# One step of a hybrid diffusion backbone: the third projection ahead of its shift, and cached keys and values behind weights

### What does this kernel compute?

```python
sh1, sc1, ga1, sh2, sc2, ga2 = modulation(c, w_mod, b_mod)      # SiLU(c) @ w_mod + b_mod, six vectors of 2048
h = rms_norm(xs, g_attn_pre) * (1 + sc1) + sh1                  # 1024 latent tokens of a core
qa, ka, va, qb, kb, vb = project(h, w_in)                       # 8 heads A; 8 query and 2 key/value heads B
oa = neighbourhood_attention(qa, ka, va, cache_a_k, cache_a_v, rpb)
ob = attend(rope(norm(qb)), concat(cache_b_k, rope(norm(kb))), concat(cache_b_v, vb))
xs = xs + ga1 * rms_norm(concat(oa, ob) @ w_out)                # then the gated MLP; 1024 context tokens likewise
```

### What was edited?

The latent `vA0` also multiplies the scaled tokens only; its result is kept in f32 (`vf`), and GpSimd adds the shift's product with the weights (`v_bias`: the shift on all 128 rows, 16 matmuls) in `v_fix`. The shift comes in eight half blocks of 256 columns, behind the weights of the three projections, in two half slots at `WX_AT`; `kvB` takes that slot. The step "S", which held `kvB` back, is gone. Cached keys A (`ck_load`) are loaded ahead, cached values A (`cv_load`) and cached B (`cb_load`) after `v_fix`. Nine units of attention A run ahead of `kvB`. Attention B's length is given as 74.0 (was 106.0) and 21.2 (was 28.0), which spreads it over all of `kA1` and `vA1`. Evictions of keys, values and B's transposes move from ScalarE to VectorE.

```diff
-             ... ("kA0", s0), ("c", 0, 0, s2), ("c", 0, 1, WX_AT), ("c", 0, 2, E_AT), ("c", 0, 3, s2), ("vA0", WX_AT), ("kvB", s2), (2, 0), (2, 1), ("qB0", s0), ...
+             ... ("kA0", s0), ("vA0", s2),
+             *(("h", jb, k, WX_AT + 8 * k) for jb in range(4) for k in range(2)),
+             ("kvB", WX_AT), ("qB0", s0), (2, 0), ("qB1", s2), (2, 1), (2, 2), (2, 3), (3, 0), ("kA1", s0), ...
...
-    for i in range(8):
+    for i in range(16):
         b = i % 6
-        p.add("k1_mm", i, b, p.bank((b,), (("kf_a" if i % 2 else "kf_d", i),)))
-        p.add("k1_out", i, b)
-        if i in (2, 5):
-            mod_col(0, i // 3, 6, 7)
-    mod_col(0, 2, 6, 7)
-    mod_col(0, 3, 6, 7)
+        if i < 8:
+            p.add("k1_mm", ...); p.add("k1_out", i, b)
+        else:
+            p.add("v1_mm", i - 8, b, ...); p.add("v1_out", i - 8, b)
+        if i in (6, 8, 10, 12, 13):
+            n = (6, 8, 10, 12, 13).index(i)
+            mod_col(0, n // 2, n % 2, 6, 7)
+    for n in range(5, 8):
+        mod_col(0, n // 2, n % 2, 6, 7)
+        if n == 5:
+            p.add("bias_load", 0)
     p.add("shift_T")
     for k, nm in enumerate(("kA0", "qA0")):
-        p.add("fix_mm", nm, 2 + k, ...)
+        p.add("fix_mm", nm, k, ...)
         p.w_done("in1" + nm, ("fx_full", nm))
+    p.add("v_bias", 2, p.bank((2,), (("vb_out", 0),)))
+    p.w_done("in1vA0", ("vb_full", 0))
+    for k, nm in enumerate(("kA0", "qA0")):
+        p.add("fix_part", nm, k)
+        p.add("fix", nm, 3 + k, ...)
+    p.add("v_fix")
+    p.add("ca", 0, 194, 5, p.bank((5,), (("ca_out", 0),)))
+    p.add("cv_load", 0)
+    p.add("bias_mask", 0)
     modulate(1, 0, 0, 512)
     modulate(1, 0, 512, 1024, "act")
...
         if first:
+            cache_B(198, 196, 7)()
             p.add("mod_begin", 3, OT_AT + 14)
...
+        while first and sA.t < 9.0:
+            sA.step()
         for k, nm in enumerate(("kvB", "qB0", "qB1")):
...
-            sB = Side(attn_B(g, (0, 1), ((2, 3), (4, 5))), 106.0)
+            sB = Side(attn_B(g, (0, 1), ((2, 3), (4, 5))), 74.0)
...
+            def v_fix():                                    # GpSimd
+                q.wait_ge(*to("vb_out", 0))
+                for t in range(NT):
+                    q.wait_ge(*(to("k_fix", 3) if t < 4 else to("q_fix", 3)))
+                    q.wait_ge(*(to("vf_a", t) if t % 2 else to("vf_d", t)))
+                    e.tensor_tensor(out=vA[:, 2 + t, :, :], in0=vf[t]..., in1=vbias..., op=ALU.add).then_inc(*by("v_fix", t))
...
             def cb_load(a):
-                q.wait_ge(*to("modcols", (0, 3)))
-                q.wait_ge(*to("mc_full", (0, 2)))
+                q.wait_ge(*to("modcols", (0, 3, 1)))
+                q.wait_ge(*to("v_fix", 7))
```

More of the change, by code:

```diff
@@ L216, in w_pump @@
                 return
-            under = [w[0] for w in self.w[max(0, i - 14):i] if w[4] < at + size and at < w[4] + w[3]]
+            under = [w[0] for w in self.w[max(0, i - 24):i] if w[4] < at + size and at < w[4] + w[3]]
             if any(n not in self.w_end for n in under):
@@ L240 @@
 M5 = {(0, 0): 0, (1, 0): 1, (2, 0): 2, (2, 2): 3}
-MODS = {"qA0": (), "kA0": (), "vA0": (), "kvB": ((2, 0), (2, 1), (2, 2)), "qB0": ((2, 3),), "qB1": ((3, 0),),
-        "kA1": ((3, 1), (3, 2)), "vA1": ((3, 3), (4, 0), (4, 1)), "qA1": ((4, 2), (4, 3))}
+MODS = {"qA0": (), "kA0": (), "vA0": (), "kvB": ((2, 0), (2, 1)), "qB0": ((2, 2), (2, 3)), "qB1": ((3, 0), (3, 1)),
+        "kA1": ((3, 2), (3, 3), (4, 0)), "vA1": ((4, 1), (4, 2), (4, 3)), "qA1": ()}
 B_STEPS = {0: [(h, s, 0) for h in range(8) for s in range(4)], 1: [(h, qb, c) for h in range(8) for qb in range(2) for c in range(10)]}
@@ L250, in plan_weights @@
     s0, s1, s2 = W_AT
-    first = [("c", 1, 0, s0), ("qA0", s1), ("c", 1, 1, s2), ("c", 1, 2, WX_AT), ("c", 1, 3, E_AT), ("kA0", s0), ("c", 0, 0, s2), ("c", 0, 1, WX_AT),
-             ("c", 0, 2, E_AT), ("c", 0, 3, s2), ("vA0", WX_AT), ("kvB", s2), (2, 0), (2, 1), ("qB0", s0), (2, 2), ("qB1", s2), (2, 3),
-             ("kA1", s0), (3, 0), ("vA1", s2), (3, 1), (3, 2), ("qA1", s0), (3, 3), (4, 0), (4, 1), (4, 2), (4, 3)]
+    first = [("c", 1, 0, s0), ("qA0", s1), ("c", 1, 1, s2), ("c", 1, 2, WX_AT), ("c", 1, 3, E_AT), ("kA0", s0), ("vA0", s2),
+             *(("h", jb, k, WX_AT + 8 * k) for jb in range(4) for k in range(2)),
+             ("kvB", WX_AT), ("qB0", s0), (2, 0), ("qB1", s2), (2, 1), (2, 2), (2, 3), (3, 0), ("kA1", s0), (3, 1), (3, 2), ("vA1", s2),
+             (3, 3), (4, 0), ("qA1", s0), (4, 1), (4, 2), (4, 3)]
     slot = slots()
@@ L259, in plan_weights @@
                     p.w_add("c%d_%d" % (e[1], e[2]), "col", (e[1], e[2]), 16, e[3])
+                elif e[0] == "h":
+                    p.w_add("h%d_%d" % (e[1], e[2]), "half", (e[1], e[2]), 8, e[3])
                 elif isinstance(e[0], str):
-                    p.w_add("in%d%s" % (g, e[0]), "in", e[0], 16, e[1], ("S",) if e[0] == "kvB" else ())
+                    p.w_add("in%d%s" % (g, e[0]), "in", e[0], 16, e[1])
                 else:
-                    p.w_add("m%d_%d" % e, "mod", e, 16, WX_AT if e == (2, 1) else s1)
+                    p.w_add("m%d_%d" % e, "mod", e, 16, s1)
             homes = (s2, s1, s0, WX_AT)
@@ L314, in plan_steps, with mod_col @@
     side.finish()
[L316 to L321, removed]
+    def mod_col(v, jb, half, b, tb):
+        key = (v, jb, half)
+        ub = p.bank((b,), (("mc_part", key),))
+        ut = p.bank((tb,), (("mc_sum", key),))
+        p.ring["part"] = p.ring.get("part", 0) + 1
+        p.add("mod_col", key, b, tb, ub, ut, p.ring["part"])
+        p.w_done("c%d_%d" % (v, jb) if half is None else "h%d_%d" % (jb, half), ("mc_full", key))
     q_use = {}
     for jb in range(4):
-        mod_col(1, jb, 6, 7)
+        mod_col(1, jb, None, 6, 7)
         p.add("scale_h", jb)
@@ L330, in plan_steps @@
             p.add("q1_mm", i, i, 4 * jb, 4 * jb + 4, q_use[i])
+    p.add("taps_in")
     for i in range(8):
@@ L335, in plan_steps @@
         p.add("q1_out", i, i)
-    for i in range(8):
+    p.add("taps", p.bank((7,), (("taps", 0),)))
+    p.add("ck_load", 0, 194)
+    for i in range(16):
         b = i % 6
-        p.add("k1_mm", i, b, p.bank((b,), (("kf_a" if i % 2 else "kf_d", i),)))
-        p.add("k1_out", i, b)
-        if i in (2, 5):
-            mod_col(0, i // 3, 6, 7)
-    mod_col(0, 2, 6, 7)
-    mod_col(0, 3, 6, 7)
+        if i < 8:
+            p.add("k1_mm", i, b, p.bank((b,), (("kf_a" if i % 2 else "kf_d", i),)))
+            p.add("k1_out", i, b)
+        else:
+            p.add("v1_mm", i - 8, b, p.bank((b,), (("vf_a" if i % 2 else "vf_d", i - 8),)))
+            p.add("v1_out", i - 8, b)
+        if i in (6, 8, 10, 12, 13):
[5 more added lines that the diff above has]
+            p.add("bias_load", 0)
     p.add("shift_T")
     for k, nm in enumerate(("kA0", "qA0")):
-        p.ring["part"] += 1
-        p.add("fix_mm", nm, 2 + k, p.bank((2 + k,), (("fx_part", nm),)))
+        p.add("fix_mm", nm, k, p.bank((k,), (("fx_part", nm),)))
         p.w_done("in1" + nm, ("fx_full", nm))
+    p.add("v_bias", 2, p.bank((2,), (("vb_out", 0),)))
+    p.w_done("in1vA0", ("vb_full", 0))
+    for k, nm in enumerate(("kA0", "qA0")):
+        p.add("fix_part", nm, k)
+        p.add("fix", nm, 3 + k, p.bank((3 + k,), (("fx_sum", nm),)), p.newstat(8))
+    p.add("v_fix")
+    p.add("ca", 0, 194, 5, p.bank((5,), (("ca_out", 0),)))
+    p.add("cv_load", 0)
+    p.add("bias_mask", 0)
     modulate(1, 0, 0, 512)
     modulate(1, 0, 512, 1024, "act")
[L352 to L361, removed]
+    p.add("rope_in")
     def cache_A(g, half, at, b):
-        p.add("ca_load", half, at)
+        p.add("ck_load", half, at)
+        p.add("cv_load", half)
         def go():
@@ L376, in cache_B @@
         return go
[L378 to L383, removed]
     def mod_block(v, cq, b, later=True):
@@ L408, in dense_in @@
             ic = icnt[0]
-            out = "q_out" if turned and nm[0] == "q" else "in_out"
+            out = "q_out" if turned or (g, nm) == (1, "vA1") else "in_out"
             u = p.bank((b,), ((out, key),))
@@ L533, in plan_steps @@
         for k, nm in enumerate(("qA0", "kA0", "vA0")):
-            if first and k < 2:
+            if first:
                 continue
[L536 to L545, removed]
+            corun(dense_in(g, nm, (4, 5, 6, 7), (0, 1), mods[nm]), 28.5, sF, 1.0 / (3 - k))
         while not first and sF.t < 10.0:
@@ L818, in build_program @@
         tst = mf(192, 512).rearrange("p (j q) -> p j q", j=4)
-        qf = [mf(172 + 4 * h, 1024) for h in range(4)]
-        kf = [mf(a, 1024) for a in (160, 164, 144, 148)]
+        qf = [mf(a, 1024) for a in (148, 180, 184, 168)]
+        kf = [mf(a, 1024) for a in (160, 164, 152, 144)]
+        vf = [mf(128 + 2 * t, 512) for t in range(NT)]
+        shB = mb(32, 2048).rearrange("p (c q) -> p c q", c=16)
+        vbias = mf(36, 512)
```

(99 more changed lines are left out.)

105 lines of the change are left out of this document (51 added, 54 removed).

### Where does the old version spend its time?

The page is one execution under the profiler, slowest core; times in us unless marked ns, Lnnn a source line. Parts: engine busy times, 40 slices in busy tenths (PEclk is TensorE's granted clock), DMA queues, the critical chain, the costliest instruction groups (busy, mean ns, idle before and its releaser), DMA issues.

```text
span 3152.2 us, 41098 instructions; the slowest of 8 cores (3139.2 to 3152.2 us)
## 1 busy us (share of the span) xinstructions
PE 2904.6 (92%) x15468; PEld 1389.0 (44%) x15468; DVE 1269.2 (40%) x1920; ACT 1008.5 (32%) x1739; POOL 289.7 (9%) x317
## 2 busy tenths in 40 slices
PE   3859888889999999999998998889999999999997
PEld 2325445444444444444444444444444444444443
DVE  2126711455540443442444355345540343443445
ACT  3036777344322220220225155244322220220223
POOL 0013500000100001001000000000000001001001
PEclk9879999999999999999999999989999999999998
DMA  9989545694949749858757995394947737747659
GB/s 200 154 125 152 87 76 81 98 184 147 111 60 116 90 57 108 84 67 117 91 70 171 159 156 91 77 168 135 128 53 93 93 52 90 81 60 93 72 70 121
DMA packets 362712, 333.71 MB, mean 106 GB/s; under 512 B 43478, under 2 KB 343302, under 8 KB 354582
## 3 DMA queue, kind: packets, MB, share of 16 engines
q0 software_dynamic: 331536, 263.48, 65.0%
q1 hardware_dynamic: 30982, 67.60, 6.9%
HBM read 533.68 MB, written 44.07 MB: 183 GB/s over the span
## 4 chain that ended last, share of the span: by engine, by line
PE 80%; DMA 7%; ACT 4%; DVE 3%; issue 3%; POOL 1%; SPq 1%; another core or an unknown queue 1%; DVEq 0%; ACTq 0%; POOLq 0%
PE PS L1221 38%; PE PS L1235 17%; PE PS L1195 7%; PE PS L1048 7%; PE PS L1045 4%; DMA M<-w_mod 3%; ACT M L1420 1%; PE PS L957 1%; DMA M<-xs 1%; PE PS L1157 1%; DMA M<-w_in 1%; DMA M<-xp 1%; PE PS L1175 1%; SPq L2022 1%; DMA M<-w_up 1%
## 5 line engine op out<-in xcount | busy, mean ns | idle before, releaser
L1221 PE MATMUL PS<-M 128*128 128x512 bf16 x5632 | 1221.8, 380 | 10.6 <-ACT M L1447 5.8
L1221 PEld LDWEIGHTS PS<-M 128*128 128x128 bf16 x5632 | 551.5, 98 | 678.8 <-issue 18.6
L1235 PE MATMUL PS<-M 128*128 128x512 bf16 x2816 | 613.6, 380 | 0.0
L1823 DVE SCALAR_TENSOR_TENSOR M<-PS,taps,M 128x1023 f32<-128x1023 f32 (+1 forms) x176 | 225.4, 1281 | 771.3 <-ACT M L1458 771.3
L1458 ACT ACTIVATE M<-PS,taps 128x1024 f32<-128x1024 f32 x176 | 211.7, 1204 | 938.5 <-PE PS L1221 938.5
L1235 PEld LDWEIGHTS PS<-M 128*128 128x128 bf16 x2816 | 275.7, 98 | 332.9 <-issue 5.7
L1048 PE MATMUL PS<-M 128*128 128x512 bf16 x1536 | 360.3, 384 | 10.1 <-DMA M<-w_in 9.3
L1826 DVE SCALAR_TENSOR_TENSOR M<-PS,taps,M 128x1023 f32<-128x1023 f32 (+1 forms) x176 | 225.5, 1281 | 18.4
L1195 PE MATMUL PS<-M 128*128 128x512 bf16 x1024 | 226.8, 383 | 1.6 <-ACT M L1409 0.8
L1048 PEld LDWEIGHTS PS<-M 128*128 128x128 bf16 x1536 | 147.5, 99 | 170.1 <-issue 21.7
L1843 DVE TENSOR_TENSOR M<-PS,M 128x512 f32<-128x512 f32 x192 | 126.8, 686 | 234.2 <-PE PS L1235 234.2
(11 more groups left out here) (185 smaller groups left out, 2069.7 us busy)
## 6 DMA issues: line engine op xcount, KB each, us to landing
M<-w_up POOLq DMA_DIRECT2D x80, 1024.0 KB, 18.3
M<-w_mod POOLq DMA_DIRECT2D x24, 2048.0 KB, 28.9
M<-w_down POOLq DMA_DIRECT2D x32, 1408.0 KB, 13.1
M<-w_in POOLq DMA_DIRECT2D x18, 2048.0 KB, 22.6
M<-xs SPq DMA_DIRECT2D x16, 1024.0 KB, 13.9
M<-w_out POOLq DMA_DIRECT2D x8, 2048.0 KB, 24.3
M<-xp SPq DMA_DIRECT2D x16, 1024.0 KB, 9.7
ys<-M SPq DMA_DIRECT2D x8, 1024.0 KB, 5.7
```

What stands on the lines that cost most here:

```text
L1221: m = e.matmul(out=bank(pb + tb), lhsT=W[:, c, hf * 256 + ci * 128:hf * 256 + (ci + 1) * 128], rhs=hT[:, c, tb * 512:(tb + 1) * 512], star ...
L1235: m = e.matmul(out=bank(b), lhsT=gT[:, k, t * 128:(t + 1) * 128], rhs=W[:, k, :], start=k == 0, stop=k == 10)
L1823: e.scalar_tensor_tensor(out=a3[:, :, 1:ln], in0=p3[:, :, 0:ln - 1], scalar=taps[:, 0, ch:ch + 1], in1=a3[:, :, 1:ln], op0=ALU.mult, op1=A ...
```

### What were the times without the change?

| what | before |
|---|---|
| time, median of 3 runs (lowest to highest) | 3218.84 us (3180.76 to 3444.23) |
| the profiled execution's own time | 3153.77 us |
| its span (slowest of 8 cores; all from 3139.2) | 3152.2 us |
| TensorE busy in the span | 2904.6 us (92%) |
| VectorE, ScalarE, GpSimd busy | 1269.2, 1008.5, 289.7 us |
| 40 to 192 us: DMA moved, as stored | 23.87 MB, mean 157 GB/s |
| 1010 to 1030 us: DMA in 256-column pieces of `w_up` | 105 GB/s mean, 2.10 MB at 92% of the engines' time |
| 0 to 240 us: TensorE busy per 40 us | 9.92, 16.57, 26.35, 38.08, 16.83, 31.00 us |
| 186.3 to 198 us: `modulate` | VectorE 5.25 us, ScalarE 11.38 us |
| GpSimd issues near 380 us | 379.71 `w_in`, 380.93 `w_mod`, 393.64 `cav` (half 1) |
| GpSimd, one f32 product 128x128, 128x256 | 0.45 us, 0.72 us |

### Did it help?

The edit cost 2.1% of the run time.

The changed kernel takes 3231.29 us (median of 4 runs, 3223.11 to 3391.53); the kernel before, timed again, 3199.80 us (3155.85 to 3444.23). The medians include runs that a slower state of the chip disturbed; the ratio, 1.0214 with a 95% interval of 1.0172 to 1.0256, leaves them out. Of 3160 us that is about 68 us. The profiled execution took 3233.85 us, with a span of 3232.0 us on core 1.

The account below looks back on a forecast made before the run. Up to 240 us the kernel was taken to wait for weights, not TensorE. 48 us of delay, about 32 net, less 12 gave +20: 3173 us against 3153.77; with the lowest timed run in view 3185 us, range 3130 to 3225.

Parts of the forecast that it names:

- 48 us of delay at `kvB`: Start of `kvB`: forecast near 282 us instead of 233.6 us, after the late shift, the cached loads and attention A.
- the end of the shift: Before the cached loads: the shift, now last and in half blocks, was to end at 202 us, 20 us later.
- the queue: Cached loads issued at 230 us behind four weight pieces, landing in order: cached B near 260 us, with TensorE waiting.
- the rival, that small loads overtake weights: At the cached loads: attention starts at 231 us, the whole ends near 3140 us; no separate chance given.
- Nine units of attention A alone: Between the transposes of cached B and `kvB`: about 17 us of attention, with `kvB` starting near 282 us.
- the mending: After the shift: its product, k and q fixes, GpSimd's eight additions of an estimated 1.2 us; done at 230 us.
- what is paid back: After `kvB`: 10 us of attention and some 6 us of later weight waits offset the 48 us, leaving about 32 us.
- the spread of the latent attention B: Latent attention B: spreading it evenly removes most of 13.9 us of waits for ScalarE, a gain of 12 us.

### Why the prediction had the direction and missed the size

**The main cause.** The kernel became 68 us slower mainly for three separate reasons, each shown by undoing it alone. The largest: the cached keys and values were issued behind four weight pieces (those of `kvB`, the first projection behind the cached loads, and three more) on the one queue that GpSimd feeds, and the plan lets TensorE do nothing before them. They took 30.3 us to landing, and TensorE stood still for 51.8 us. With the loads put ahead of the three pieces behind `kvB` they landed in 5.7 us, and the kernel's last down-projection came 26.8 us earlier. The even spread of attention B in the context tokens (a given length of 21.2 in place of 28.0) cost 23.3 us at the end, and the late reading of the shift's half blocks 18.7 us. The three edits together gave 49.4 of 71.3 us back, a ratio of 1.0054 in place of 1.0214.

**The sum, term by term.** Forecast: 48 us of delay at `kvB`, less 16 us and 12 us paid back, left 20 us. Measured, as means of the eight cores: 66.6 us at `kvB`, less 14.6 us up to the latent output projection and 2.3 us up to the context tokens, and 21.4 us more in their attention, for which the forecast had no term. So three steps failed: the end of the shift came too late, too little was paid back, and the term for the context tokens was missing.

**Right: the queue.** The prediction said that the cached loads would land behind the four weight pieces issued before them and that TensorE would wait for the cached keys B. They did, after 63 us of transfers in a row (221 to 284 us on core 7, 160 GB/s); the rival, that small loads overtake weights, did not happen. Nine units of attention A alone were put at 17 us; from the transposes of the cached keys B to `kvB` it took 17.7 us.

**Wrong in size: the end of the shift.** It was put at 202 us and came at 220.9 us (mean of eight cores). The prediction named the two half slots that are freed only between projection matmuls, and allowed too little for them. TensorE took the first half only behind seven runs of `kA0`, at 155.1 us on core 7, and the transfers ran dry: 47 GB/s from 145 to 150 us, 3 GB/s from 150 to 155 us. The last three halves then came with waits of 0.0, 6.99 and 7.37 us. The rate by which the halves were priced, 131 GB/s, was not held either: 116 GB/s from 185 to 221 us. With the products set earlier in TensorE's order and nothing else, the shift ended at 205.0 us.

**Nearly right: the mending. Late with the shift: what it holds.** From the shift's last product to the cached loads' issue the forecast had 28 us (202 to 230 us), and 30 us were measured (219.5 to 249.9 us on core 7). In it, GpSimd's eight additions took 14.35 us against an estimated 1.2 us each: the last two took 1.25 and 1.31 us, and the six that ran beside VectorE's q fixes, mask addition and copy 1.70 to 3.31 us. Cached B landed at 284 us against a forecast of 260 us: 18 of these 24 us because the weights ahead of it started at 221 us, not 203 us, the rest because some 10.1 MB crossed in that stretch and not only the four pieces' 8.4 MB. So `kvB` came at 302.2 us, not 282 us.

**Wrong in size: what is paid back.** Of a forecast delay of 48 us at `kvB`, 16 us were to come back in the next stage, 10 us of attention and 6 us of waits for weights. Of the 66.6 us measured, 7.1 us came back up to `kA1`. On core 7 the attention was paid back: between `kvB` and `kA1` TensorE is busy 132.8 us instead of 141.9 us. The waits for weights were not there to save: 1.4 us before and 2.9 us after, since the one long wait, 6.4 us, stands ahead of `kvB`'s first product and was in its start already. With 12 us for the spread of the latent attention B the credit was 28 us; up to the latent output projection it was 14.6 us.

**Wrong in its reason: the latent attention B.** Its spread was to hide 13.9 us of waits for ScalarE's exponentials. Over the whole stage on core 7 these were 16.1 us before and 13.6 us after, and with the old length put back alone they fell further, to 11.2 us: the spread does not hide them. The stage became 7.5 us shorter, and 6.1 us went away again with the old length; 4.6 of these were busy time for the same matmuls. TensorE's granted clock shows where. With the old length, attention B ends early, TensorE comes to a block of `w_mod` before it has landed and waits for it on every core, 2.7 to 6.1 us (3.9 to 7.0 us in the kernel before), and on core 7 the clock falls there to 0.50, the lower of its levels of 1.2 and 2.4 GHz (in the kernel before too, 575 to 580 us). With the new length no core waited for that block; on core 7 the clock stayed at 1.00, on the others it fell less and for a shorter time.

**Missing: the context tokens.** The prediction took the same edit of their attention B for nothing and left it out of the sum. It cost 21.4 us in its stage. Each transpose (x2 below) needs VectorE's scaling of the product of a few rows before (128x129). TensorE's timeline on core 7 before, where a dense run of eight projection matmuls (x8) falls now between the two, now elsewhere:

```profile
1947.30 0.40 PE L1175 MATMUL PS<-M 128*128 128x129 bf16 x4
1947.54 1.89 PE L1048 MATMUL PS<-M 128*128 128x512 bf16 x8
...
1949.48 0.28 PE L1182 MATMUL PS<-identb,M 128*128 128x128 bf16 x2
...
1957.18 0.27 PE L1182 MATMUL PS<-identb,M 128*128 128x128 bf16 x2 [1.51 <-DVE M L1777]
```

And after, where the dense run stands ahead of the product in every step:

```profile
1995.69 1.89 PE L1077 MATMUL PS<-M 128*128 128x512 bf16 x8
1997.41 0.39 PE L1204 MATMUL PS<-M 128*128 128x129 bf16 x4
1997.64 0.38 PE L1186 MATMUL PS<-M 128*128 128x256 bf16 x2
1998.75 0.27 PE L1211 MATMUL PS<-identb,M 128*128 128x128 bf16 x2 [0.73 <-DVE M L1821]
```

Before, with the given length 28.0, 15 of 32 transposes waited, 18.8 us in all; at 21.2, 31 waited, 37.5 us. With the old length back and nothing else the stage took 353.6 us (354.1 before, 375.5 changed).

**Not settled.** With the three undone the kernel is still 0.5% slower. In that run the last down-projection is 21.9 us late and `kvB` 33.5 us, of which 7.0 us lie ahead of `kA0`. The shift ends at 212.5 us against 185.4 us before; that this comes from its place behind the weights of `vA0` and from the halves is likely and not shown, as putting it back ahead was not tried. Nor was the move of evictions to VectorE undone, nor GpSimd's additions.

### What carries over to other kernels?

Before an issue is moved later, list what will then be ahead of it on the same queue, and what the first engine in program order does until it lands: here a load of 64 KB paid for all the pieces of 2 MB ahead of it. A pair of slots streams only if the reader takes a piece as soon as it is there. An even interleave can lock two loops in step; look at which operation stands directly behind which, since a wait, here 1.2 us on average, is then paid at nearly every step.

### What did the runs show of the hardware that was not expected?

*One queue in order, another beside it.* While the cached keys B (64 KB, GpSimd's queue, issued at 252.1 and 253.5 us) took 30.3 us, a load of 256 KB that SyncE issued at 250.0 us took 9.7 us, in the middle of the same weight traffic:

```profile
L2044 SPq DMA_DIRECT2D M<-ropeR x1: 345/345/345, 250.0 to 250.0; - x1
...
DMA to landing us min/median/max: 9.7/9.7/9.7
```

The Trainium skill, "DMA: Bandwidth & Descriptors", section "Queues, rings and completion order", says that each DMA engine alternates between the queue rows that have work, packet by packet, and, of the queues that SyncE and ScalarE issue on, that each ring's descriptors are taken in order. If GpSimd's queue is taken in order as well, a load waits for all of its own queue and only shares with another. The trace agrees, 30.3 us against 9.7 us for four times the bytes.

*VectorE and GpSimd slow each other.* The four q fixes of VectorE took 3.27 us in the kernel before and 5.77 us beside GpSimd's additions; the mask addition 2.29 and 3.35 us, the copy behind it 0.83 and 1.70 us. VectorE's timeline on core 7 after, and GpSimd's additions (shortest, median and longest, ns):

```profile
235.48 5.77 DVE L1633 TENSOR_SCALAR M<-M,stats 128x1024 bf16<-128x1024 f32 x4 [3.05 <-ACT M L1344]
241.17 3.35 DVE L1656 TENSOR_TENSOR M<-M,maskb 128x4096 bf16<-128x4096 bf16 x1
244.62 1.70 DVE L1660 COPY M<-M 128x2560 bf16<-128x2560 bf16 x1
```

```profile
L1970 POOL TENSOR_TENSOR M<-M x8: 1253/1708/3309, 235.6 to 248.6; 128x512 bf16<-128x512 f32 x8
```

The addition of 3.31 us is the one beside the mask addition. The transfers are not the reason: the mask addition of the kernel before took its 2.29 us while DMA moved 152 GB/s (224 to 236 us), and the second one of the changed kernel, at 540 us with no such additions beside it, 2.28 us.

The Trainium skill, "GPSIMD Engine Reference", section "Specifications", says that GpSimd shares its interfaces to the on-chip memory with VectorE, with contention for VectorE's instructions that have two inputs there or run in a mode that uses two ports. The mask addition has two such inputs and fits; whether the others ran in such a mode no row shows. What it cost here was hidden, since TensorE waited for the cached keys behind the weights anyway; with those loads ahead, the additions stand on the way.

*The clock at rest.* From 240 to 280 us of the changed kernel core 1's TensorE has no instruction and a granted clock of 0.50 (the lower level), and in the next 40 us 0.78; the first attention products after the wait take 0.63 us where they later take 0.38 us.
